# Gated delta rule in a two-layer diffusion block: its triangular matrices built before latent attention, their 32 by 32 diagonal blocks inverted by substitution on GpSimd, two doubling levels left on TensorE

### What is the reference?

```python
def gated_delta_chunked(q, k, v, g, beta, s0):
    ...
    gc = jnp.cumsum(g, axis=-1)
    ...
    decay = jnp.where(lower, jnp.exp(jnp.where(lower, diff, 0.0)), 0.0)
    kb = k * beta[..., None]
    a_mat = jnp.where(strict, jnp.einsum('bhnid,bhnjd->bhnij', kb, k) * decay, 0.0)
    tmat = a_mat + jnp.eye(A_CHUNK, dtype=F32)
    u = lax.linalg.triangular_solve(tmat, v * beta[..., None], left_side=True, lower=True, unit_diagonal=True)
    w = lax.linalg.triangular_solve(tmat, kb * jnp.exp(gc)[..., None], left_side=True, lower=True, unit_diagonal=True)
    qk = jnp.einsum('bhnid,bhnjd->bhnij', q, k) * decay
    ...
    def step(s, xs):
        qg_i, kg_i, u_i, w_i, qk_i, gl_i = xs
        v_new = u_i - jnp.einsum('bhid,bhde->bhie', w_i, s)
        o = jnp.einsum('bhid,bhde->bhie', qg_i, s) + jnp.einsum('bhij,bhje->bhie', qk_i, v_new)
        s = s * gl_i[..., None, None] + jnp.einsum('bhid,bhie->bhde', kg_i, v_new)
        return s, o
```

### What does the change do?

The normalisation of queries and keys moves ahead of latent attention, its squares into the token projection. A new stage ("ga") follows it and builds, for all four chunks and both directions, the triangular matrices and the masked query-key matrices in one go. While latent attention's projections and the attention itself run, GpSimd inverts the 32 by 32 blocks on the diagonals of all 32 matrices by substitution ("sub"); the blocks of all matrices lie side by side, so that one column step is one multiplication, one subtraction and one change of sign. The delta rule then needs two levels of doubling (32 to 64, 64 to 128), with the next step's levels placed between the products of the running step. The inverse is applied to the residual (values minus key times state) instead of to values and keys apart. The order of the first weight loads changes, the row biases are loaded with two transfers instead of eight, and the output projection's weights wait for the last steps of the delta rule, because the new matrices lie in their regions.

```diff
-STAGES = ["prep", "norm0", "win", "tok", "mproj", "matt", "l2", "gdn", "gout", "out0", "norm1", "up",
+STAGES = ["prep", "norm0", "win", "tok", "l2", "ga", "mproj", "matt", "sub", "kv", "gdn", "gout", "out0", "norm1", "up",
           "down", "norm2", "qkv", "natt", "out1", "norm3", "route", "moe", "final"]
...
-        ada_chunk(0, 0, 0)
-        ada_chunk(0, 1, 1)
-        win_chunk(0, 2)
-        ada_chunk(0, 2, 0)
-        ada_chunk(0, 3, 1)
-        win_chunk(1, 0)
-        ada_between("win", 0, (1,))
-        win_chunk(2, 2)
-        ada_between("win", 1, (1,))
+        for i in range(4):
+            ada_chunk(0, i, i % RING)
+        win_chunk(0, 1)
+        win_chunk(1, 2)
+        ada_between("win", 0, (0,))
+        win_chunk(2, 1)
+        ada_between("win", 1, (0,))
...
+            pool.wait_ge(x_turned, 1)
+            for c in range(31):
+                if c:
+                    tmp = XTMP[:, 0:c * (31 - c)].rearrange("p (k r) -> p k r", k=c)
+                    seq(pool.tensor_tensor(tmp, XS[:, 0:c, c:c + 1].to_broadcast([P, c, 31 - c]),
+                                           XS[:, c:c + 1, c + 1:32].to_broadcast([P, c, 31 - c]), ALU.mult))
+                    seq(pool.tensor_tensor(XS[:, 0:c, c + 1:32], XS[:, 0:c, c + 1:32], tmp, ALU.subtract))
+                seq(pool.tensor_scalar(XS[:, c, c + 1:32], XS[:, c, c + 1:32], -1.0, None, ALU.mult))
+            pool.nop().then_inc(x_ok, 1)
+            for v in range(2 * NT):
+                last = pool.tensor_tensor(QKM[v], QKM[v], heads(UP if v % 2 == 0 else LO), ALU.mult)
+            seq(last)
+            pool.wait_ge(x_turned, 2)
+            low, unit_ = (CM[:, SMALL, a:a + 32].rearrange("p (a b) -> p a b", a=1).to_broadcast([P, 32, 32])
+                          for a in (0, 32))
+            seq(pool.tensor_tensor(MS[:, :, 96:P], MS[:, :, 96:P], low, ALU.mult))
+            seq(pool.tensor_tensor(MS[:, :, 96:P], MS[:, :, 96:P], unit_, ALU.add))
+            pool.nop().then_inc(done["pool"], 1)
...
+            def masked(s, l):
+
+                for d in dirs:
+                    b, v = DIR[d], 2 * TILE_OF[d][s] + d
+                    if s:
+                        pool.wait_ge(g_lev, level(l, d, s - 1))
+                    pool.tensor_tensor(b[f"L{l}"], MS[:, 4 * v:4 * v + 4, :], heads((LEV5, LEV6)[l - 5]),
+                                       ALU.mult).then_inc(g_mask, 1)
+
+            def keys(s):
+
+                for d in dirs:
+                    t = TILE_OF[d][s]
+                    if s:
+                        pool.wait_ge(g_o, both(d, s))
+                    pool.tensor_tensor(DIR[d]["kg"], KTOK[:, t, :].rearrange("p (h n) -> p h n", h=4),
+                                       per_head(EG[:, d, 1, t, :]), ALU.mult).then_inc(g_vec, 1)
+
+            def values(s):
+
+                t = TILE_OF[0][s]
                 if s:
-                    pool.wait_ge(g_seg, both(d, s))
-                for h in range(4):
-                    last = pool.tensor_scalar(b["gU"][:, h, :], CM[:, UP if d == 0 else LO, :],
-                                              GB8[:, t, 0, 4 * d + h:4 * d + h + 1], None, ALU.mult)
-                last.then_inc(g_gU, 1)
-
-            for d in dirs:
-                gU(0, d)
+                    pool.wait_ge(g_R, both(0, s))
+                pool.tensor_tensor(VBETA, VTOK[:, t, :].rearrange("p (h n) -> p h n", h=4),
+                                   per_head(GB8[:, t, 1, 0:4]), ALU.mult).then_inc(g_vec, 1)
+
+            masked(0, 5)
+            masked(0, 6)
+            values(0)
             for s in range(NT):
-                for d in dirs:
-                    b = DIR[d]
-                    pool.wait_ge(g_exp, both(d, s + 1))
-                    pool.tensor_tensor(b["dec"], b["dec"], heads(SLO if d == 0 else SUP), ALU.mult)
-                    pool.tensor_tensor(b["decT"], b["decT"], heads(UP if d == 0 else LO), ALU.mult).then_inc(g_msk, 1)
-                for d in dirs:
-                    b = DIR[d]
-                    pool.wait_ge(g_A, both(d, s + 1))
-                    if s:
-                        pool.wait_ge(g_vn, both(d, s))
-                    seq(pool.tensor_tensor(b["Dm"], b["A"], heads(LEV), ALU.mult))
-                    pool.tensor_tensor(b["Dm"], heads(IDENT), b["Dm"], ALU.subtract).then_inc(g_D1, 1)
-                for n in range(1, LEVELS):
-                    for d in dirs:
-                        b = DIR[d]
-                        if n == 1:
-                            pool.wait_ge(g_AT, both(d, s + 1))
-                            if s:
-                                pool.wait_ge(g_M1, both(d, (LEVELS - 1) * s))
-                        else:
-                            pool.wait_ge(g_M1, both(d, (LEVELS - 1) * s + n - 1))
-                        pool.tensor_tensor(b["LT"], b["AT"], heads(LEV + n), ALU.mult).then_inc(g_LT, 1)
-                for d in dirs:
-                    if s + 1 < NT:
-                        gU(s + 1, d)
+                if s + 1 < NT:
+                    masked(s + 1, 5)
+                keys(s)
+                if s + 1 < NT:
+                    masked(s + 1, 6)
+                    values(s + 1)
...
+            for v in range(2 * NT):
+                t, d = v // 2, v % 2
+                dve.wait_ge(a_kk, t + 1)
+                dve.wait_ge(a_exp, v + 1)
+                for h in range(4):
+                    dve.scalar_tensor_tensor(MS[:, 4 * v + h, :], PS[:, t % 2, h * P:h * P + P],
+                                             GB8[:, t, 1, 4 * d + h:4 * d + h + 1], (DEC, DECT[1])[d][:, h, :],
+                                             ALU.mult, ALU.mult)
+                dve.tensor_tensor(QKM[v], PS[:, 2 + t % 2, :].rearrange("p (h n) -> p h n", h=4), DECT[d],
+                                  ALU.mult).then_inc(a_M, 1)
...
+            dve.wait_ge(x_ok, 1)
+            dve.transpose(MS[:, :, 96:P].rearrange("p m k -> p k m"), XS).then_inc(x_turned, 1)
...
+                    t = TILE_OF[d][s]
+                    dve.wait_ge(g_kqS, pair(0, d, s))
+                    if d == 0:
+                        dve.wait_ge(g_vec, 3 * s + 1)
                     for h in range(4):
-                        beta = GB8[:, t, 1, 4 * d + h:4 * d + h + 1]
-                        dve.scalar_tensor_tensor(b["A"][:, h, :], PS[:, B + 3, h * P:h * P + P], beta,
-                                                 b["dec"][:, h, :], ALU.mult, ALU.mult)
-                    dve.tensor_tensor(b["decT"], PS[:, B, :].rearrange("p (h n) -> p h n", h=4), b["decT"],
-                                      ALU.mult).then_inc(g_A, 1)
+                        v = VBETA[:, h, :] if d == 0 else VTOK[:, t, h * DK:h * DK + DK]
+                        last = dve.scalar_tensor_tensor(DIR[d]["R"][:, h, :], PS[:, 4 * d, h * DK:h * DK + DK],
+                                                        NBE[:, d, t, h:h + 1], v, ALU.mult, ALU.add)
+                    last.then_inc(g_R, 1)
...
                     dve.wait_ge(g_o, both(d, s + 1))
-                    seq(dve.tensor_copy(OD[:, d, t, :], PS[:, B + 3, :]))
                     for h in range(4):
-                        hs = slice(h * DK, h * DK + DK)
-                        dve.scalar_tensor_tensor(OD[:, d, t, hs], PS[:, B + 2, hs], EG[:, d, h:h + 1],
-                                                 OD[:, d, t, hs], ALU.mult, ALU.add)
-                        last = dve.scalar_tensor_tensor(b["S"][:, h, :], b["S"][:, h, :], EG[:, d, 8 + h:9 + h],
-                                                        PS[:, B + 1, hs], ALU.mult, ALU.add)
-                    last.then_inc(g_S, 1)
+                        last = dve.scalar_tensor_tensor(b["S"][:, h, :], b["S"][:, h, :], EG[:, d, 2, t, h:h + 1],
+                                                        PS[:, 4 * d, h * DK:h * DK + DK], ALU.mult, ALU.add)
+                    last.then_inc(g_So, 1)
...
+            for v in range(2 * NT):
+                t, d = v // 2, v % 2
+                tc = slice(t * P, t * P + P)
+                pe.wait_ge(a_gU, v + 1)
+                if v >= 2:
+                    pe.wait_ge(a_exp, v - 1)
+                if d == 0:
+                    for h in hh:
+                        mm(PS[:, 5, h * P:h * P + P], GU[0][:, h, :], after[0], start=True, stop=True)
+                mm(PS[:, 4 + 2 * d, :], after[d], GU[d].rearrange("p h n -> p (h n)"), start=True, stop=True).then_inc(a_seg, 1)
+                if d == 0:
+                    if t >= 2:
+                        pe.wait_ge(a_M, 2 * t - 2)
+                    for h in hh:
+                        mm(PS[:, t % 2, h * P:h * P + P], qkvT[:, 4 + h, tc], qkvT[:, 4 + h, tc], start=True, stop=True)
+                    for h in hh:
+                        last = mm(PS[:, 2 + t % 2, h * P:h * P + P], qkvT[:, 4 + h, tc], qkvT[:, h, tc], start=True, stop=True)
+                    last.then_inc(a_kk, 1)
...
```

(166 more changed lines are left out.)

371 lines of the change are left out of this document (183 added, 188 removed).

### What does the profiler show before the change?

One profiled execution on the slowest core, in us unless ns is written; L12 is line 12 of the kernel. 1 busy time (PEld: TensorE's weight loads), 2 busy tenths in 40 slices (PEclk: granted clock), 3 DMA queues, 4 the chain that ended last, 5 costly groups with the idle time before them and its releaser, 6 DMA issues.

```text
span 2461.7 us, 26412 instructions
## 1 busy us (share of the span) xinstructions
PE 2132.4 (87%) x10797; PEld 1322.7 (54%) x10798; DVE 698.0 (28%) x1415; ACT 536.9 (22%) x836; POOL 433.3 (18%) x216
## 2 busy tenths in 40 slices
PE   4987897888688999799798987899898899898786
PEld 2773476777565777587785643334342334343332
DVE  3911554555532000234203523111111111011112
ACT  3312342111322121123322411110111011111111
POOL 1420005444222433332531200000000000000000
PEclk8998888999888999899897988999999999999998
DMA  7343100000023455313224546987799997799995
GB/s 294 137 177 133 46 1 1 1 1 1 1 68 104 171 172 193 150 69 117 72 103 40 67 157 258 415 342 295 261 418 404 416 356 284 257 417 404 416 408 224
DMA packets 147158, 483.08 MB, mean 196 GB/s; under 512 B 23300, under 2 KB 48245, under 8 KB 132677
## 3 DMA queue, kind: packets, MB, share of 16 engines
q1 hardware_dynamic: 146016, 478.15, 52.2%
q10 hardware_dynamic: 997, 2.75, 0.3%
HBM read 479.82 MB, written 1.05 MB: 195 GB/s over the span
## 4 chain that ended last, share of the span: by engine, by line
PE 54%; DMA 9%; DVE 4%; SPq 2%; ACT 2%; issue 2%; POOL 0%; DVEq 0%; ACTq 0%; POOLq 0%
PE PS L2067 18%; DMA BIG<-in_od_exp_wu 8%; PE PS L1610 7%; PE PS L1612 7%; PE PS L1611 7%; PE PS L2113 5%; SPq L522 2%; PE PS L1995 2%; PE PS L1754 1%; PE PS L2043 1%; DMA BIG<-in_od_exp_wd 1%; PE PS L1915 1%; DVE HB L1085 1%; PE PS L2058 1%; PE PS L1997 1%
## 5 line engine op out<-in xcount | busy, mean ns | idle before, releaser
L2067 PE MATMUL PS<-BIG,QB 128*64 128x448 f32 x2560 | 517.1, 559 | 71.1 <-DMA BIG<-in_od_exp_wu 46.6
L2067 PEld LDWEIGHTS PS<-BIG,QB 128*64 128x64 f32 x2560 | 184.1, 141 | 384.6 <-issue 377.4
L2113 PE MATMUL PS<-BIG,QB 128*64 128x512 f32 x1120 | 247.2, 594 | 4.2 <-DMA BIG<-in_od_exp_wd 4.2
L562 POOL TENSOR_TENSOR BIG_parts<-BIG,QB_parts 128x2048 fp32r<-128x2048 f32 x33 | 152.7, 4627 | 280.8 <-ACT QB_parts L688 280.8
L2113 PEld LDWEIGHTS PS<-BIG,QB 128*64 128x64 f32 x1120 | 91.0, 137 | 154.4 <-issue 152.1
L562 POOL TENSOR_TENSOR BIG_parts<-BIG,BIG_parts 128x2048 fp32r<-128x2048 f32 (+1 forms) x28 | 126.0, 4501 | 264.2 <-ACT BIG_parts L688 264.2
L1611 PE MATMUL PS<-HB_parts,QB_parts 128*128 128x512 f32 x352 | 137.3, 390 | 0.0
L1526 DVE TENSOR_TENSOR HB<-HB,PS 128x512 f32<-128x512 f32 x36 | 24.7, 687 | 388.4 <-PE PS L2043 388.4
L1611 PE MATMUL PS<-BIG_parts,BIG_parts 128*128 128x512 f32 (+1 forms) x336 | 128.1, 381 | 0.0
L1610 PE MATMUL PS<-ZS_parts,BIG_parts 128*128 128x512 f32 (+1 forms) x240 | 92.5, 385 | 10.0 <-DVEq L1095 8.1
L1612 PE MATMUL PS<-BIG_parts 128*128 128x512 f32 (+1 forms) x256 | 96.8, 378 | 0.0
(11 more groups left out here) (348 smaller groups left out, 3454.2 us busy)
## 6 DMA issues: line engine op xcount, KB each, us to landing
BIG<-in_od_exp_wg SPq DMA_DIRECT2D x64, 1792.0 KB, 18.4
BIG<-in_od_exp_wu SPq DMA_DIRECT2D x64, 1792.0 KB, 21.4
BIG<-in_od_exp_wd SPq DMA_DIRECT2D x64, 1792.0 KB, 21.2
BIG<-in_ada_w SPq DMA_DIRECT2D x24, 2048.0 KB, 7.9
BIG<-in_od_w_qkv SPq DMA_DIRECT2D x6, 2048.0 KB, 7.9
BIG<-in_ev_ffn_wg SPq DMA_DIRECT2D x11, 1024.0 KB, 8.9
BIG<-in_ev_ffn_wu SPq DMA_DIRECT2D x11, 1024.0 KB, 11.2
BIG<-in_ev_ffn_wd SPq DMA_DIRECT2D x5, 2048.0 KB, 7.6
```

The source lines that it names most:

```text
L562: pool.tensor_tensor(r12(w), w, r12(high), ALU.subtract).then_inc(split_l, 1)
L2067: last = mm(PS[at:at + 64, bank, 0:GROUP], XG[:, 4 * part + k, r0:r0 + 64], wgu[u][:, k, GROUP * c:GROUP * c + GROUP], start=(part + k == ...
L2113: last = mm(PS[64 * n:64 * n + 64, bank, :], HET[:, 7 * q + k, c0:c0 + 64], slot_e[:, a, :], start=(q + k == 0), stop=(q == NPAIR - 1 and ...
```

### What were the times without the change?

| what | value |
|---|---|
| median of 3 runs | 2463.62 us (2462.86 to 2466.55) |
| the profiled execution's own time | 2463.51 us |
| span of the profile | 2461.7 us, 26412 instructions |
| TensorE matmul busy | 2132.4 us, 87% of the span |
| VectorE busy | 698.0 us, 28% |
| ScalarE busy | 536.9 us, 22% |
| GpSimd busy | 433.3 us, 18%, 216 instructions |
| granted TensorE clock, mean | 0.929 |

### Faster or slower?

Change in run time: -7.5%.

The changed kernel takes 2279.41 us (median of 4 runs, 2278.45 to 2281.91) against 2463.24 us of the kernel before on the same chip: a ratio of 0.9255, 95% interval 0.9239 to 0.9271. That is 184 us less. The forecast was 2322 us, 2300 to 2350: the direction was right, and the gain was larger than the range allowed.

A forecast was written before the change was run, and what follows sets the result against it. TensorE's dependent products were taken to bound the delta rule: -171 us there, +27 matrices, +8 open work, +4 slowed VectorE, -6 squares, -3 loads, together -141 us, giving 2322 us, between 2300 and 2350 us.

The forecast's parts named there:

- TensorE's products bound the changed stage: Delta rule: 80 products left in a step, 19 us of TensorE; state chain and GpSimd's some 10 us fit beside them.
- 22 us a step and 14 us to fill, 102 us for the stage: Changed delta rule: its four steps and pipeline filling take 102 us instead of 273, so 171 us gained.
- The look-ahead that I credited with it: Delta rule: the next step's levels fill the state chain's gaps, so that chain fits beside 19 us of TensorE products.
- the substitution fits on idle GpSimd: Ahead of the delta rule: 91 dependent operations, 55 us, fit GpSimd's idle time of 198 us.
- The rival of 3 us for each small operation: Substitution: over 3 us each makes 280 us on GpSimd against about 130, kernel about 2475 us; chance of slower 0.03.
- What is given back ahead of the delta rule: Stretches before the delta rule: added work less savings there, forecast at +30 us.
- The stage of the matrices: New stage before latent attention building all matrices: costs about 27 us, four tiles at 5 to 6 us and its start.
- The work behind latent attention: Between latent attention and delta rule: the last transpose and two GpSimd passes stand open, 8 us.
- The slowed rotation: Ahead of the delta rule: an added 4 us for slowed VectorE work.
- The normalisation and the turning of keys and values: Ahead of the delta rule: the squares moved under the token projection give back 6 us.
- The reordered first loads: First weight loads: their new order gives back 3 us.
- What lies behind the delta rule: All stages after the delta rule: forecast as unchanged, with no term in the sum.

### Why was the prediction right in its direction and too small in its size?

**The main cause.** The delta rule fell from 279.8 to 76.5 us, by 203.3 us, more than the whole 184.9 us that the span lost (24.1 us were given back ahead of it, 5.7 us gained behind it). The 203 us have three parts, by TensorE's records in the stage. Products: 1760 instructions became 640, and at 0.1117 us, their pace at full clock, that is 125 us. Waits for other engines: 51.6 us became 2.9 us. The remaining 29.5 us are the rest of the difference and were not parted further; some of it is the clock, for in the stage before eight products took 3.78 us behind a wait of 5.4 us, at a granted clock of 0.50, and 2.33 us elsewhere, at 1.00; the mean of the stage was 0.92, after 1.00. With only the four levels left out of the old order, the stage took 185.2 us, 95 us less, and TensorE still waited 48.6 us: fewer levels mainly take out products, 768 instructions or 86 us. The other 109 us come with the rest of the change, and 46 us of them are waits. The longest of these had been for the step's own triangular matrix and its first masks (29.4 us in the four steps), which now stand ready. What the matrices built ahead and the inverse applied to the residual bring apart was not run.

**That TensorE's products bound the changed stage** was right. With 24 of its 80 products done twice, a step took 5.36 us more, which is their full price at 0.223 us. Of an old step of 68.2 us some 51 us were taken as products and 17 us as hand-overs; by the records they were 49 us and 13 us of waits, the rest lower clock and what was not parted.

**The step that failed: 22 us a step and 14 us to fill, 102 us for the stage.** The stage measured 76.5 us. These 25.5 us are the largest part of the 43.9 us by which the gain was missed (141 us forecast, 184.9 us by the spans), and so the main reason why 2279.41 us came out instead of 2322 us; the old stage's length makes 6.8 us, the work ahead 5.9 us, the part behind 5.7 us. A step measured 17.87 us, the filling 9.8 us (401.2 to 410.95) and the last step, which has no levels of a following step to carry, 13.2 us: 9.8 + 3 x 17.87 + 13.2 = 76.5 us. Three things were mis-sized. To 19 us of products in a step I had added 3 us of hand-overs; in the three full steps there are none, and the whole stage shows 2.9 us of waits, all in its filling. A product took 0.223 us and not 0.235 us, 1 us in a step. And the filling and four full steps count the first step's levels twice: 64 instructions, 7.1 us. The hand-overs stay hidden because one direction's copy or subtraction runs under the other's products, as the timelines show; the old order took the directions in turn as well and still waited, so this covers short hand-overs and not a matrix that is built inside the step. The look-ahead that I credited with it is the smaller part: with the next step's levels taken out from between the products, a step was 19.0 us and the stage 79.9 us. The length of the old stage was taken too small, four periods of 68.2 us, 273 us, against 279.8 us with its fill and end.

**That the substitution fits on idle GpSimd** was right, and was the condition for all else. It was forecast at 55 us and took 45.7 us; GpSimd was idle for 85.04 us behind it. Doing each multiplication four times stretched it to 100.1 us, and the kernel took 2278.25 us, no longer than without. The rival of 3 us for each small operation was far off: an operation on 30 elements took 0.24 us and one on 240 took 0.62 to 0.69 us.

**What is given back ahead of the delta rule** was forecast at +30 us and measured +24.1 us, but by terms that cancel, so that the nearness is partly luck. The stage of the matrices costs about 20 us (forecast 27). The work behind latent attention costs 7.0 us (forecast 8). The slowed rotation costs 5.2 us (forecast 4). The normalisation and the turning of keys and values save 13.2 us (forecast 6). The reordered first loads were to save 3 us; the stretch up to the end of the token projection is 2.9 us shorter, but not at that place: VectorE's modulation at its beginning ends 1.2 us later than before, and the gain lies behind it, where it was not followed. One term was missing: four transposes of the diagonal blocks, 7.72 us on VectorE, stand ahead of the copies that TensorE waits for. Put behind these copies, they no longer hold TensorE for 6.6 us, but the kernel gained only 4 us (2275.08 us), since other VectorE work then met GpSimd's masks.

**What lies behind the delta rule** was forecast as unchanged and took 5.7 us less, in parts of either sign. Up to the feed-forward layer it was 3.9 us slower. From there to the router it was 5.5 us shorter, 4.7 us of that from the first row maximum of the neighbourhood attention on: TensorE worked there at a mean granted clock near 0.55, close to the lower of its two levels (1.2 of 2.4 GHz), for 23 us instead of 33 us. The experts' loop, eight waves long, was 3.4 us shorter by the seven intervals between their starts (843.1 to 839.7 us), though no instruction of it changed. It isn't fixed by its own instructions alone: with 96 products added ahead of it that nothing reads, the seven intervals took 812.2 us and the kernel 2268.26 us, less than the changed one, although the added products themselves cost some 17 us. So the 5.7 us lie in stages whose own instructions the change leaves alone, what moved them was not shown, and a difference of 10 us between two such kernels can't be read from their totals alone.

### What carries over to other kernels?

Where two independent chains share one engine that serves them in turn, count that engine's instructions at the pace that back-to-back rows show, and add a hand-over only where the other chain can't cover it. Building operands ahead of a serial step can be worth as much as taking arithmetic out of it (here 109 us and 95 us of the stage, with 24 us given back where the matrices are built), because the waits for masks and transposes leave the step too; look then for the small operations that hand the work to the idle engine, for they land on the path. Compare such a change by its stages as well as by its total, since a later loop can change its length without a change of its own.

### What did the runs show of the hardware that was not expected?

The experts' loop runs faster or slower with what stands ahead of it. With 52 packets of instruction loads in the whole run the seven intervals took 812 us, with 70 packets 823 us, with 114 to 122 packets 840 to 843 us; from 1250 us to 2300 us there were 8 such packets in the fastest kernels, 71 in the changed one and 66 in the kernel before. In the changed kernel TensorE waits in five of the seven intervals for 8.0 to 8.7 us, 41.9 us together, with nothing to wait for but its own issue; in the fastest kernels such waits come to under 0.5 us. The Trainium skill's page "Runtime: NRT & Kernel Launch", section "Instruction fetch mechanics", says that instructions come in blocks through the engine's own queue, and that a taken branch to a block that isn't held has to fetch it before execution goes on. The trace of the changed kernel fits that: waits of 8.0 to 8.7 us, and fewer loads where they are gone. It isn't shown, and the kernel before, with as many loads and intervals as long, has only 15.9 us of such waits and more waits for weights. The two fast kernels had 384 more TensorE instructions ahead of the loop and also reached it some 17 us later than the changed one; the one with 70 packets has 768 product instructions fewer than the kernel before; which of this decides, and which block is missed, was not followed.

VectorE's operations that read two operands from SBUF, and its copies from SBUF to SBUF, were slowed while GpSimd ran its masks. In the rotation of the changed kernel (VectorE's timeline) L1340 has one operand in PSUM, the other two lines have both in SBUF:

```profile
298.93 1.03 DVE L1341 TENSOR_TENSOR BIG<-BIG,CS 32x256 f32<-32x256 f32 x1
300.00 1.37 DVE L1342 TENSOR_TENSOR BIG<-BIG,HB 32x256 f32<-32x256 f32 x1
301.29 0.41 DVE L1340 TENSOR_TENSOR HB<-PS,CS 32x256 f32<-32x256 f32 x1
...
304.54 0.42 DVE L1341 TENSOR_TENSOR BIG<-BIG,CS 32x256 f32<-32x256 f32 x1
```

Until GpSimd's masks end the operations of the two lines take 1.03 to 1.43 us, behind that 0.42 us; the line with an operand in PSUM stays at 0.41 us throughout. Seven copies of 32 by 512 went from 2.43 to 8.82 us when they fell beside the masks. The Trainium skill's page "SBUF — State Buffer", section "SBUF: two separate sides", says that the two engines share a pair of ports as a lock held for a whole instruction, which a VectorE operation needs with two inputs from SBUF or in its modes with two ports; these times, near the 1.3 us of one GpSimd mask for each VectorE operation, agree with that.
